# A decoder step on one core: the sample rows' front moved beside the first prompt tile

## The diff under test

The sample's stages N to M go into group 0, beside tile 0. Its queries, keys and values are written to DRAM (qd, vd) and read again for decode attention, as its half-finished merge was already (md). Decode is no longer a stage of the row but a second background stream of its own, over slots 6 to 17, with its buffers in memory that no group uses. Tile 3 is group 2, in slots 17 to 22; the sample's last steps (au, O, K) share that group's weights, and group 3 is gone. Group 1's norm is no longer done ahead of slot 0. Memory places, PSUM bank turns and the semaphores that mark the end of a stage are adapted. Cut to its core:

```diff
 HEADS_AT_ONCE = {0: 4, 1: 4, 2: 2, 3: 2}
 GROUPS = []
-for items_, late_ in (([0], [0]), ([1, 2], [1, 2]), ([3, PT], [3]), ([], [PT])):
+for items_, late_ in (([0, PT], [0]), ([1, 2], [1, 2]), ([3], [3, PT])):
     GROUPS.append(Group(len(GROUPS), items_, late_, list(GROUPS)))
-WITH_SAMPLE, LAST = 2, 3
+FIRST, SECOND, THIRD = GROUPS
...
-PARTS_OF_TIME = [([(0, s) for s in "NQARTGMOK"], -2.0, -1.0), ([(1, "N")], -0.98, -0.92), ([(1, s) for s in "QARTGMOK"], -0.3, 5.95),
-                 ([(2, s) for s in "NQARTGMOK"], 6.02, 14.2), ([(3, "D")], 14.25, 26.0), ([(3, s) for s in "MOK"], 26.05, 28.7)]
+PERIODS = 2 * DECB
+DECODE_UNITS = 4 * PERIODS
+DECODE_SPAN = (6.0, 17.0)
+DEC_AT = KV_AT + 3 * D
+SPANS = {0: (-2.0, -1.0), 1: (0.05, 5.95), 2: (17.1, 21.9)}
...
-    def __init__(self, stages):
-        self.stages = stages
-        self.due = next(stages, None)
+    def __init__(self, *streams):
+        self.streams = [[next(s, None), s] for s in streams]
 
     def until(self, s):
-        while self.due is not None and self.due <= s:
-            self.due = next(self.stages, None)
+        while True:
+            due = [x for x in self.streams if x[0] is not None and x[0] <= s]
+            if not due:
+                return
+            first = min(due, key=lambda x: x[0])
+            first[0] = next(first[1], None)
...
-        W_PIECES = [(g.no, n, k) for g in GROUPS for n in block_order(g) for k in range(pieces(n))]
+        W_PIECES = [(g.no, n, k) for g in GROUPS for n in W_ORDER for k in range(pieces(n))]
...
-        KP = [mem(KV_AT + 2048 * (1 - k), 4, 512) for k in range(2)]
-        VP = [mem(W_AT + 2048 * k, 4, 512) for k in range(2)]
+        KP, VP = [mem(DEC_AT + 2048 * k, 4, 512) for k in range(2)], [mem(DEC_AT + 4096 + 2048 * k, 4, 512) for k in range(2)]
...
-                mixer = Background(pe_mixer(pe))
+                mixer = Background(pe_mixer(pe), pe_decode(pe))
...
+                g, a = FIRST, AREA[0]
+                load_state(0)
+                load_state(1)
+                load_weights(sp, 0, "gb1", 0)
+                drained(0, "Q", "pe", "act")
+                sp.dma_start(qd, mem(RING_AT + 15 * D, 2 * P)).then_inc(qs_stored, 16)
+                sp.dma_start(vd, a["Vs"][0:NS, :]).then_inc(qs_stored, 16)
+                states()
+                load_weights(sp, 0, "bu0", 0)
...
+                drained(1, "K", "pe", "act")
+                sp.wait_ge(xd_stored, 16 * SECOND.ln)
+                sp.wait_ge(h2_stored, 16 * SECOND.ln)
+                sp.wait_ge(qs_stored, 32)
...
+                sp.dma_start(QTs.rearrange("p a n -> p (a n)"), qd[:, 0:P]).then_inc(qs_in, 16)
+                sp.dma_start(KTs.rearrange("p a n -> p (a n)"), qd[:, P:2 * P]).then_inc(qs_in, 16)
+                sp.dma_start(Vs[0:NS, :], vd).then_inc(qs_in, 16)
+                sp.wait_ge(table_in, 16)
                 load_cache()
-                drained(LAST, "D", "pe", "act", "dve")
-                sp.dma_start(AREA[LAST]["M"][0:NS, 0, :], md[0]).then_inc(ms_in, 16)
-                sp.dma_start(AREA[LAST]["SGA"][0:NS, :], md[1]).then_inc(ms_in, 16)
-                load_weights(sp, LAST, "au1", 0)
+                g, a = THIRD, AREA[2]
+                load_x(g)
+                load_weights(sp, 2, "gb0", 0)
+                drained(2, "R", "pe", "act", "dve")
```

More of the change, by code:

```diff
@@ L196, in memory_of @@
[L196 to L204, removed]
@@ L216, with stage_units @@
[L216 to L223, removed]
+def stage_units(g, s):
+    k, e, p = len(g.tiles), len(g.late), g.sample
+    return {"N": g.n + 1, "Q": 3 * (k + p) + 4, "A": g.steps + 4, "R": 4 * (k + p) + 4, "T": RH * k + (4 + 4 * DECB) * p + 3,
+            "G": 2 * (k + p) + 4, "M": 8 * k + (6 if p else 2) + 3, "O": 2 * e + 5, "K": 4 * e + 4}[s]
@@ L226, in stage_times @@
+STAGE_LENGTH = {0: dict(N=10, Q=35, A=25, R=45, T=65, G=30, M=65, O=30, K=55),
+                1: dict(N=8, Q=33, A=70, R=47, T=22, G=26, M=74, O=31, K=61),
+                2: dict(N=6, Q=20, A=60, R=30, T=20, G=18, M=60, O=35, K=55)}
+SPANS = {0: (-2.0, -1.0), 1: (0.05, 5.95), 2: (17.1, 21.9)}
 def stage_times():
     out = {}
-    for stages, lo, hi in PARTS_OF_TIME:
-        total = sum(stage_cost(q, s) * STAGE_UNITS[s][1](GROUPS[q]) for q, s in stages)
+    for g in GROUPS:
+        lo, hi = SPANS[g.no]
+        total = sum(STAGE_LENGTH[g.no].values())
@@ L231, in stage_times @@
         at = 0.0
[L232 to L235, removed]
+        for s, length in STAGE_LENGTH[g.no].items():
+            out[g.no, s] = (lo + (hi - lo) * at / total, (hi - lo) * length / total / stage_units(g, s))
+            at += length
     for t in GATE_ORDER:
@@ L238, in stage_times @@
         out[t, "L"] = (lo, (hi - lo) / 7)
+    lo, hi = DECODE_SPAN
+    out["decode"] = (lo, (hi - lo) / (DECODE_UNITS + 12))
     return out
@@ L247, in when, with decode_when @@
     return lo + one * unit
+def decode_when(unit):
+    lo, one = STAGE_TIMES["decode"]
+    return lo + one * unit
 class Background:
-    def __init__(self, stages):
-        self.stages = stages
-        self.due = next(stages, None)
+    def __init__(self, *streams):
+        self.streams = [[next(s, None), s] for s in streams]
     def until(self, s):
-        while self.due is not None and self.due <= s:
-            self.due = next(self.stages, None)
+        while True:
[4 more added lines that the diff above has]
+            first[0] = next(first[1], None)
 def bass_decoder_step(nc, ins, outs, consts):
@@ L371, in dve_done @@
             dve.memset(nothing[0:1, 1, k:k + 1], 0.0).then_inc(done["dve"], 1)
-        bank_full, bank_free = sems("bank_full", 5), sems("bank_free", 5)
-        bank_uses = [0] * 5
-        turns = {"projection": 0, "turn": 0, "all": 0}
+        bank_full, bank_free = sems("bank_full", 8), sems("bank_free", 8)
+        bank_uses = [0] * 8
+        turns = {}
         def take(b):
@@ L403, in wait_free @@
         def wait_free(eng, *uses):
-            for b in range(5):
+            for b in range(8):
                 k = max([u[1] + 1 for u in uses if u[0] == b], default=0)
@@ new lines, in __init__ @@
+                self.order = []
+                for c in range(len(names) + 1):
+                    if c < len(names):
+                        self.order += [(c, t) for t in tiles]
+                    if c - 1 in sampled:
+                        self.order.append((c - 1, PT))
+                for n, (c, t) in enumerate(self.order):
+                    self.use[c, t] = take_next(g, kind)
+                    nxt = c + 1 if t == PT else c
+                    if nxt in sampled and nxt not in self.part and (t == PT or t == tiles[-1] and c - 1 not in sampled):
+                        self.part[nxt], self.parts_at[n] = take_next(g, kind), nxt
+                        self.earlier[nxt] = max([c_ for c_ in self.part if c_ < nxt], default=None)
@@ L558, in bass_decoder_step @@
                 if g.sample:
[L559 removed]
+                    own = take(0), take(1), [[take(2), take(3)] for b in range(DECB)]
                 plan[q, "T"] = work, *uses, own
             elif stage == "G":
[L562 to L563 removed]
+                pr = Products(g, ["gb0", "gb1"], "projection", g.tiles, all_sampled(2))
+                plan[q, "G"] = pr, [take_next(g, "turn") for _ in pr.order]
             elif stage == "M":
[L565 removed]
+                plan[q, "M"] = Products(g, MERGE, "all", g.tiles, (0, 1, 2, 3, 4, 6) if g.sample else (5, 7) if PT in g.late else ())
             elif stage == "O":
[L567 to L569 removed]
+                turned = {(t, k): take_next(g, "all") for t in g.late for k in range(2)}
+                pr = Products(g, ["wo0", "wo1"], "all", g.tiles, (0, 1) if PT in g.late else ())
+                plan[q, "O"] = turned, pr, {(t, k): take_next(g, "all") for t in g.late for k in range(2)}
             elif stage == "K":
[L571 removed]
+                key_turn = [take(2 + k % 2) for k in range(4)] if g is FIRST else []
                 q_items = [(c, t) for c in range(4) for t in g.late]
@@ L574, in bass_decoder_step @@
                 t_use = [take(2) for _ in q_items]
-                s_use = [take(4)] if PT in g.late else [take(3 + n % 2) for n in range(len(q_items))]
+                s_own = take(4) if PT in g.late else None
+                s_use = [take(3) if t != PT else s_own for c, t in q_items]
                 plan[q, "K"] = key_turn, q_items, q_use, t_use, s_use
@@ L578, in bass_decoder_step @@
                     w_last[q, f"wq{c}"] = q_use[n]
-            elif stage == "D":
-                plan[q, "D"] = [(b, n - 1) for b, n in enumerate(bank_uses) if n]
+                if g is SECOND:
+                    plan["decode"] = [(b, n - 1) for b, n in enumerate(bank_uses) if n]
         for t in GATE_ORDER:
@@ L643, in products @@
         def products(g):
-            return [(n, c, t) for n, (c, t) in enumerate(plan[g.no, "M"].order) if c % 2 or not g.n]
```

(167 more changed lines are left out.)

538 lines of the change are left out of this document (213 added, 325 removed).

## The computation

```python
def layer(x):                              # prompt rows, and sample rows with the same weights
    h = rms_norm(x, norm_g)
    qa, ka, va, qb, kb, vb, gb, ga_pre, gb_pre = split(h @ w_in)      # 1024 -> 6656
    o_a = stick_breaking_attention(norm(qa), norm(ka), va)            # sample: over cache_k, cache_v pages
    o_b, state = retention(rotary(qb), rotary(kb), vb, state)         # 4 heads, state 128 x 256 each
    y_a = o_a @ w_a_up
    y_b = (rms_norm(o_b) * silu(gb)) @ w_b_up
    x = x + (sigmoid(ga_pre) * y_a + sigmoid(gb_pre) * y_b) @ w_out
    h2 = rms_norm(x, norm_ffn_g)
    s = sub_key_scores(h2 @ peer_w_q)      # 8 heads: 16 of 128 x 128 experts each
    x = x + sum_k(softmax(top)_k * gelu(peer_u[e_k] . h2) * peer_v[e_k])
    return x + sigmoid(rms_norm(x, norm_ple_g) @ w_ple_gate) * (p @ w_ple)
```

## The kernel as it stood

| what | before |
| --- | --- |
| time, median of 3 runs | 2612.19 us (2606.53 to 2613.48) |
| the profiled execution's span | 2612.8 us |
| TensorE busy | 1798.1 us (69%) |
| VectorE busy | 1260.5 us (48%) |
| ScalarE busy | 498.4 us (19%) |
| GpSimd busy | 1285.1 us (49%) |
| bytes moved by DMA, mean rate | 913.48 MB, 350 GB/s |
| GpSimd waits for the first normed rows (start of the expert work) | 196.9 us |
| first and last of the eight stores of the sample's retention state | 948.2 and 1031.1 us |

### Profiler output for the unedited kernel

One profiled execution on the slowest core, in us unless ns is written; L12 is line 12 of the kernel. 1 busy time (PEld: TensorE's weight loads), 2 busy tenths in 40 slices (PEclk: granted clock), 3 DMA queues, 4 the chain that ended last, 5 costly groups with the idle time before them and its releaser, 6 DMA issues.

```text
span 2612.8 us, 31489 instructions
## 1 busy us (share of the span) xinstructions
PE 1798.1 (69%) x10486; PEld 867.7 (33%) x10486; DVE 1260.5 (48%) x3211; ACT 498.4 (19%) x1057; POOL 1285.1 (49%) x1172
## 2 busy tenths in 40 slices
PE   5989699999967755795656666666665632456637
PEld 2444344443425222232233344334433310112212
DVE  1115675435366756435435345354453566644561
ACT  2112222102222010211122222222222100001211
POOL 0005365335447655534564444355353477746773
PEclk8999899999988966897877768777776766687768
DMA  6679879889979998999999999999999999999996
GB/s 218 235 270 350 310 274 361 322 318 366 384 264 318 395 358 314 341 365 375 367 339 387 400 383 389 374 399 393 399 381 340 399 380 400 403 337 407 354 375 241
DMA packets 338178, 913.48 MB, mean 350 GB/s; under 512 B 36865, under 2 KB 46242, under 8 KB 337378
## 3 DMA queue, kind: packets, MB, share of 16 engines
q0 software_dynamic: 160512, 580.99, 58.7%
q1 hardware_dynamic: 138386, 257.46, 27.5%
q10 hardware_dynamic: 39120, 73.02, 7.7%
HBM read 894.82 MB, written 16.52 MB: 349 GB/s over the span
## 4 chain that ended last, share of the span: by engine, by line
DMA 29%; PE 22%; POOL 7%; issue 4%; SPq 4%; DVE 3%; ACT 1%; ACTq 1%; POOLq 0%; DVEq 0%
DMA arena<-in_cache_k_dram 14%; POOL arena L2286 7%; DMA arena<-in_peer_v_dram,arena 4%; PE ps L478 4%; PE ps L810 4%; PE ps L2275 4%; DMA arena<-in_w_in_dram 3%; PE ps L821 2%; SPq L1318 2%; PE ps L1136 2%; DMA arena<-in_peer_w_q_dram 2%; PE ps L881 2%; SPq L1319 1%; DMA arena<-in_w_out_dram 1%; DMA out_ret_sample_dram<-arena 1%
## 5 line engine op out<-in xcount | busy, mean ns | idle before, releaser
L2286 POOL DMA_INDIRECT arena<-in_peer_u_dram,arena x544 | 583.6, 1073 | 723.4 <-PE ps L2275 549.4
L2286 POOL DMA_INDIRECT arena<-in_peer_v_dram,arena x544 | 660.2, 1214 | 382.9 <-DVE arena L2190 222.7
L2190 DVE CUSTOM_DVE_ANT_0 arena<-arena 128x1024 f32<-128x1024 f32 x544 | 644.2, 1222 | 229.1 <-DMA arena<-in_peer_u_dram,arena 211.8
L478 PE MATMUL ps<-arena 128*128 128x512 f32 (+1 forms) x1472 | 689.9, 623 | 86.9 <-DMA arena<-in_w_in_dram 27.5
L2275 PE MATMUL ps<-arena 128*32 128x512 f32 x2176 | 323.9, 709 | 212.3 <-DMA arena<-in_peer_v_dram,arena 212.3
L478 PEld LDWEIGHTS ps<-arena 128*128 128x128 f32 (+1 forms) x1472 | 278.2, 195 | 472.9 <-issue 368.7
L810 PE MATMUL ps<-arena 128*128 128x128 f32 x1024 | 190.3, 346 | 278.2 <-DMA arena<-in_cache_k_dram 246.0
L810 PEld LDWEIGHTS ps<-arena 128*128 128x128 f32 x1024 | 149.7, 177 | 360.4 <-DMA arena<-in_cache_k_dram 273.8
L2275 PEld LDWEIGHTS ps<-arena 128*32 128x32 f32 x2176 | 73.0, 123 | 387.1 <-issue 384.9
L1332 ACT ACTIVATE arena<-ps 128x512 f32<-128x512 f32 x256 | 141.3, 593 | 231.6 <-PE ps L810 206.3
L2283 POOL DMA_DIRECT2D arena<-h_for_experts x80 | 41.1, 529 | 197.0 <-DMA h_for_experts<-arena 196.9
(11 more groups left out here) (221 smaller groups left out, 1641.2 us busy)
## 6 DMA issues: line engine op xcount, KB each, us to landing
arena<-in_w_in_dram SPq DMA_DIRECT2D x156, 512.0 KB, 8.0
arena<-in_cache_k_dram SPq DMA_DIRECT2D x256, 256.0 KB
arena<-in_cache_v_dram ACTq DMA_DIRECT2D x256, 256.0 KB
arena<-in_peer_w_q_dram SPq DMA_DIRECT2D x64, 512.0 KB, 13.2
arena<-in_w_out_dram SPq DMA_DIRECT2D x32, 512.0 KB, 9.9
arena<-in_w_b_up_dram SPq DMA_DIRECT2D x24, 512.0 KB, 6.9
arena<-h_for_experts POOLq DMA_DIRECT2D x80, 128.0 KB, 10.6
arena<-in_peer_u_dram,arena POOLq DMA_INDIRECT x544, 11.8
```

The lines of the kernel that those rows point to most:

```text
L478: last = pe.matmul(bank[0:rows(t), :], x[:, c, cs], weight(pe, g.no, name, c), start=(c == 0), stop=(c == nd - 1))
L2190: dve.tensor_tensor_reduce(ring[j], ring[j], HREP[:, g, :], 1.0, 0.0, ALU.mult, ALU.add, A16[:, p, 4 * g + a:4 * g + a + 1]).then_inc(u_us ...
L2286: pool.indirect_dma_start(ring[j], None, table, bass.IndirectOffsetOnAxis(ap=IDX[:, i % 3, 4 * g + a:4 * g + a + 1], axis=0)).then_inc(row ...
```

## Measured

The kernel now needs 3.6% more time.

The changed kernel takes 2705.5 us (median of 4 runs, 2699.66 to 2712.86) against 2610.85 us before: ratio 1.0356, 95% interval 1.0317 to 1.0395. It is 95 us slower.

A forecast was written before the change was run, and what follows sets the result against it. Once expert gathers run, the DMA engines were taken to bound the kernel, after a front held back by TensorE. 2612 + 108 - 64 - 15 - 15 - 20 = 2606 us, range 2550 to 2660 us.

The forecast's parts named there:

- a longer front: Ahead of the expert gathers: the sample's projections and state chain move in and lengthen the front by about 108 us.
- bytes saved: Behind the front: fourth late-weight pass, w_a_up, key load and states leave, 23 MB at about 360 GB/s, 64 us off.
- better rates behind the front: Middle stretch, decode and third group: faster gathers 15 us, decode perhaps 15 us, lighter third group perhaps 20 us off.
- the sample's products on TensorE: In the front: the sample's projections cost TensorE 37.1 us (L488) and 15.7 us (L503), counted as 37 + 16 us.
- the chain of states: In the front: eight state stores, 82.9 us under contention, estimated at 45 us with less traffic, L990 included.
- 3.4 slots of gathers: Middle stretch shrinks from 8.2 to 4.8 slots; 57 MB of gathers run at 389 instead of 353 GB/s, some 15 us off.
- a lighter third group: Third group: one tile's attention with no sample stages in between frees perhaps 20 us.
- The term on decode: Decode stretch: 11 slots of expert work instead of 11.75 beside decode free perhaps 15 us.
- The way to the other side: Whole kernel: front's 108 us in full, transfers behind at old mean rate, only bytes off, 2656 us; slower had chance 0.39.

## Afterwards

### Why the prediction was wrong

The forecast was 2606 us (2550 to 2660), the measured time 2705.5 us. It was the sum 2612 + 108 for a longer front - 64 for bytes saved - 50 for better rates behind the front.

- **Main cause of the outcome: the sample's front, in series ahead of the expert work.** With the sample's stages left out of the front, the kernel took 2597.7 us, about 108 us less, and the expert work started 100.7 us earlier. In the front, the stretch ahead of the first expert gather, the DMA engines of the changed kernel are 57% busy at 194 GB/s. The queue that loads the weights waits there 150 us for TensorE's products to free a buffer and 55 us for the chain of retention states; in the front of the kernel before it waits 131 us for TensorE and has no such chain. In the kernel before, the same sample work lay beside expert gathers, in slots where the DMA engines were busy for 0.95 of the time. Work that had been hidden behind transfers was moved to where few transfers can run.
- **The front's term was nearly right, 13 us too large.** Forecast: 37 us and 16 us for the sample's products on TensorE, 45 us for the chain of states, 10 us for waits, 108 us in all. Measured: 37.1 and 15.7 us, 44.8 us from the first state store to the last, and a front 95 us longer than before. No row gave the 45 us, so that it was hit so closely is luck; its reason, less traffic, is borne out: a state store landed in 3.0 instead of 11.3 us.
- **The saved bytes: the amount was right, the price too high.** The forecast took off 64 us for 23 MB that leave the stretch behind the front, at 360 GB/s. By the windows this stretch moved about 24.5 MB less (15.5 MB less in the whole kernel, since the states moved into the front), and its packet time, the time for which packets keep the DMA engines busy, fell by about 47 us. With 14.7 MB of late weights loaded once more behind tile 3 the packet time grew by 30 us and the kernel took about 32 us longer. Both come to about 2 us for each MB, where the forecast had 2.8.
- **The step that failed: 50 us for better rates behind the front.** The forecast let 3.4 slots of gathers run at 389 instead of 353 GB/s (15 us), counted decode beside 11 instead of 11.75 slots as a gain (15 us), and took 20 us for a lighter third group. Better rates would mean less idle time of the DMA engines (the span without its packet time), 50 us less in all; it became about 51 us more, 34 us between the front and slot 6 (the next point) and 17 us behind slot 6. From slot 6 to the end the changed kernel gained 33 us for all reasons together, bytes included; its rate there is 363 GB/s against 368 before.
  - The freed gathers went into slots that hold nothing else, and those moved 372 GB/s at a DMA share of 0.98, not 389. The 389 GB/s came from slots in which cache pages are loaded beside the gathers. In the slots with gathers alone GpSimd, which issues them, waited for nobody: its 161 gathers, with the gaps between them, fill the 230 us.
  - The term on decode probably had the wrong sign. With decode over 8 slots instead of 11 the kernel took 2769.1 us, about 64 us more, at the same bytes, because the DMA share of the stretch fell from 1.01 to 0.93. The step from 11.75 to 11 was not run alone, but the traces point the same way: the stretch with decode holds 11 slots instead of 12 and moves some 14 MB less, an estimated 37 us at its own 376 GB/s, and is only 21 us shorter.
  - The 20 us for a lighter third group were not tested alone. The five slots beside tile 3's stages took 376.3 us, 75 us each; before, the eight slots beside tile 3 and the sample took 542.2 us, 68 us each.
- **What the forecast left out: the late start of group 1 (tiles 1 and 2).** The change no longer norms its rows ahead of slot 0. VectorE came to them behind the dots of slot 0 and the top-k of slot 2, TensorE stood for 31.8 us, and from the first normed rows to slot 6 it took 605.9 instead of 569.8 us. With the norm put back ahead of slot 0 the kernel took 2691.2 us, about 15 us less; beside the front without the sample the same edit brought 21.6 us. In the traces of these two pairs the stretch up to slot 6 became 25 and 27 us shorter. The diff shows the change, in a line of the time table; the forecast put it at nothing and gave no reason. Some 8 to 11 of the 36 us stay unexplained.
- **The sum with what was measured:** 2612 + 95 + 36 - 33 = 2710 us for the profiled execution of 2710.9 us. In the forecast's own terms: its 2606 us, plus 50 us of idle time that was not saved, plus 51 us of idle time that was added, plus 17 us that the bytes did not bring, minus 13 us for the front, are 2711 us. The way to the other side that the forecast named, 2656 us, had the front in full and the bytes alone off; so it had no place for the 51 us of idle time either.

Without the sample's front and with the early norm the kernel took 2576.0 us, 39 us less than the kernel before on the same chip. That kernel also moves 9 MB less than the changed one and leaves the sample's stages out, so what the change does behind the front is worth less than 40 us; it could not carry a front that is 95 us longer.

One statement ahead of the prediction needs a limit: decode's buffers lie in memory that no group uses only while decode runs. They cover the weight buffers and the groups' areas, so decode and a group still exclude each other, and the queue loads tile 3's rows and weights when decode has ended. Slots 17 to 21, in which these loads run, show a DMA share of 0.92.

### What to carry to other kernels

In a kernel that is bound by transfers, split the span into packet time and idle time of the DMA engines (the queues' shares of the page, times the span), and ask of each part of a change which of the two it moves. Here bytes that left or entered the well-filled stretches came off or on at about 2 us for each MB, less time than the mean rate of those stretches would give. Work taken out of a stretch full of transfers and put in front of the first gathers came on in full. In the slots with gathers alone the engine that issues them had no time left over, so ask what paces that engine too. Before a background stage is moved, look at what it ran ahead of: the head start of the next group is part of the schedule.

### What was not expected of the hardware

Slots with gathers alone do not move more bytes a second than slots that mix gathers with page loads: 372 GB/s at a DMA share of 0.98 in 230 us of them, against 376 GB/s at 1.01 in the decode stretch. Yet 100 us of the kernel before (2200 to 2300 us, gathers beside the last group's weights) moved 404 GB/s at 1.03. The 372 GB/s are an uneven mean: of 40 slices of 5.7 us, 28 moved 371 to 414 GB/s and twelve 215 to 347. One of the dips, and a stretch behind it:

```profile
2298.20:2309.60 11.40, 0.00 (x0) 0.00 (x0) 9.89 (x19) 0.00 (x0) 9.82 (x6) 0.50 0.83 267
2311.00:2340.00 29.00, 12.85 (x64) 2.56 (x64) 13.94 (x48) 0.61 (x3) 21.99 (x24) 0.62 1.01 388
```

In the dip VectorE runs its dots back to back, and the four gathers of peer_u that GpSimd issues meanwhile take it 1.99 us each, 2.29 us from one to the next; 512 KB in 2.29 us are 229 GB/s. In the stretch behind it nearly all gathers take 0.93 to 1.02 us, some 1.24 us apart. Two further dips (2387 to 2398 us and 2435 to 2446 us) show the same pairing. That the dots slow the issue is a reading of this coincidence; no run isolates it.

The Trainium skill, in the page "DMA: Bandwidth & Descriptors", section "Where 436 GB/s comes from", gives 435 GB/s as the ceiling of the 16 ports and about 358 GB/s as the memory's limit for one core, half of a stack's 716 GB/s, and lets the latter bind for loads from memory. This kernel runs on one core, and here the measured 404 GB/s, and 376 GB/s over 875 us, lie above that half and below the ceiling; the measurement decides.
